# A two-layer transformer on one core: when modulation columns, head weights and query steps are issued, retimed

## The chip, the cores and the metric

One core of one Trainium2 chip. The metric is the device time of one execution in microseconds (us), median over the runs.

## The reference

```python
def reference(x, c, ctx, c_ctx, w_mod, ..., c_2, positions_2, ...):      # x: (1, 256, 2048), f32
    x = first_block(x, c, ctx, c_ctx, ...)
    return second_block(x, c_2, positions_2, ...)
# first_block, layer 0 (latent tokens and context, 256 each), layer 1 (latent tokens alone at the end):
#   shift, scale, gate = split(silu(c) @ w_mod[layer] + b_mod[layer], 3)
#   x_in = x * (1 + scale) + shift
#   layer 0: p = x_in @ a_w_in; conv branch (1024 wide) and 8 heads of attention from low-rank q and kv,
#            keys shared by context and latent; y = (concat(conv, attn) * silu(gate_p)) @ a_w_out
#   layer 1: 16 query heads of 128, 4 key/value heads, rms norm and 2-d rope on q and k,
#            softmax over 512 keys, gated, @ c_w_out
#   x = layer_norm(ALPHA * x + gate * y) * ln_g + ln_b
# second_block, layers 2 and 3:
#   shift, scale, gate = split(silu(c_2) @ w_ada[l] + b_ada[l], 3)
#   h = rms_norm(x) * (1 + scale) + shift;  p = h @ w_in[l]
#   gated linear attention, gated delta rule, differential attention; x = x + gate * (concat @ w_out[l])
```

## The kernel before, in words

Activations stay in SBUF with the 2048 features on partitions (16 blocks k of 128) and tokens along the free dimension. All wide products run over one stream of 346 weight tiles of 2048x128, numbered q through the phases `ac_in` (49 tiles, context, layer 0), `ax_in` (49, latent), `ac_out`, `ax_out` (16 each), `cc_in` (8), `cx_in` (40, layer 1), `c_out` (16), `s_in2` (60), `s_out2` (16), `s_in3`, `s_out3`. j is the tile's number in its phase. A tile goes through four engines:

- SyncE loads it (1 MB, `load`, L689) into one of 4 slots when tile q-4 is done.
- ScalarE rounds it to f32r (`upper`, L821), DVE subtracts that from the tile for the low part (`lower`, L1340). Both do this two tiles ahead (`LEAD`).
- TensorE does 3 x 16 = 48 matmuls of 128x256 (`part_of_tile`, L2232), in two halves, into PSUM bank G[q % 2].
- ScalarE (`result`, L834) or DVE reads the bank.

All other work is hung into this stream. Each engine runs its own loop over j, and a generator per phase (`mla`, `norm`, `gqa`, `mixers`) yields due slots: slot 2j is after the first half of tile j, 2j+1 after the second. `chain.upto(slot)` runs what is due. Each engine waits for the others' steps by counting semaphores whose names stand in step lists (`latent_steps`, `group_steps`), so the lists and the code must have one order.

**Modulation columns.** The products of `silu(c)` with `w_mod` and `w_ada_2` come in blocks of 256 columns. 16 blocks are done ahead of the first tile. The next 24 go over TensorE as *gemv units*: 192 loads of 256 KB (`load_gemv`, L673) into two buffers that lie in the constants, two matmul groups of k each (L2180), 8 units to a block; then ScalarE copies the rows (L860), TensorE turns them into columns in the free part of a bank G (L2135), and DVE adds the bias into `mod` (`mod_event`, `mod_store`, L1315 or L1320), which also lets the bank go (`gemv_out`). The last 56 blocks are *pool units*: 224 loads of 512 KB (`load_pool`, L682) into two buffers, multiplied and summed by GpSimd (L778 to L788), turned by TensorE (L2194), taken by DVE (`pool_out`). `gemv_units_by(q)` and `pool_units_by(q)` say how many units are loaded by tile q; a unit loaded with tile q is used at tile q - 2 of TensorE's stream, since loads run ahead. SyncE waits in `load_gemv` and `load_pool` until the buffer's last user is done, and everything behind it in its queue waits with it.

**Head weights.** The 8 heads of layer 0 run in `mla`, once in `ac_in` and once in `ax_in`, head h at slot 24 + 8h, that is in tile j = 12 + 4h. Their weights (`head_weights`, L706 and L707, 384 and 512 KB) are loaded behind the tile and the units of SyncE's turn j.

**Layer 1's queries.** In `gqa` each of 16 query heads has two units n (query blocks of 128), at `unit_slot(n)` = 27 + 3n // 2: scores `s`, maximum `nm`, exponential `e`, normalisation `p`, transposes `t`, values `v`. A head's query is scaled (`qs`), rotated by a matmul (`rot`) and roped (`rope`) ahead of its first unit.

## Time and profile before

| what | value |
|---|---|
| time, median of 3 runs | 3124.42 us (3123.89 to 3124.79) |
| the profiled execution's own time | 3124.42 us |
| its span, first to last instruction | 3122.6 us |
| TensorE busy | 2886.0 us, 92% |
| DVE, ScalarE, GpSimd busy | 54%, 38%, 46% |
| mean granted clock of TensorE | 0.948 of full |
| moved by DMA | 599.07 MB, mean 192 GB/s |

Read it with care: a busy TensorE is one whose pipelined matmuls overlap, so 92% doesn't say how near it is to its peak. What matters is where it stands still, and what ended that.

### The profile page before, as it was taken

Reading aid. Unit: us, or ns where it says so; the run is one execution under the profiler, and the core shown is the slowest. Engines: PE = TensorE matmul, PEld = TensorE weight load, DVE = VectorE, ACT = ScalarE, POOL = GpSimd, SP = SyncE. Lnnn points to the kernel's source line nnn. Section 1 sums busy time; section 2 is a strip of 40 time slices with the busy share of each in tenths; the row PEclk is TensorE's granted clock in tenths of the full one; section 3 lists DMA queues with packets and bytes.
Section 4 is the critical chain, followed back from the end, with each engine's and each line's share of the span. In section 5 each row is a group of like instructions: output and inputs, shape, how many; then the busy total and the mean of one; then the engine's idle time right before and its main releaser. Section 6 shows DMA issues by size and latency. Waiting matters only on the chain.

```text
span 3122.6 us, 51080 instructions
## 1 busy us (share of the span) xinstructions
PE 2886.0 (92%) x22147; PEld 2642.3 (85%) x22147; DVE 1686.8 (54%) x1884; ACT 1191.8 (38%) x1382; POOL 1436.8 (46%) x1071
## 2 busy tenths in 40 slices
PE   5789999999998998899999859799999798999998
PEld 3578888888887998898889859799889798898988
DVE  3343445644444656565566555664665656554654
ACT  1233344333333332334565233433453344333442
POOL 0046666965555875555237615444447553400000
PEclk9799999999999999999999979899999899899999
DMA  9998888987778986575447726555558566443554
GB/s 341 276 297 255 249 239 250 285 245 223 218 224 248 252 224 173 152 201 163 131 139 207 188 57 180 147 159 149 146 158 219 162 182 164 134 117 100 129 148 142
DMA packets 945631, 599.07 MB, mean 192 GB/s; under 512 B 21622, under 2 KB 944000, under 8 KB 944256
## 3 DMA queue, kind: packets, MB, share of 16 engines
q1 hardware_dynamic: 943616, 582.83, 66.6%
q10 hardware_dynamic: 1792, 12.97, 1.0%
q8 instruction: 175, 2.87, 0.4%
q14 instruction: 48, 0.39, 0.0%
HBM read 589.46 MB, written 6.29 MB: 191 GB/s over the span
## 4 chain that ended last, share of the span: by engine, by line
PE 79%; DVE 9%; DMA 5%; ACT 2%; issue 2%; POOL 1%; SPq 0%; DVEq 0%; ACTq 0%; POOLq 0%
PE G L2232 56%; DMA ring<-in_w_mod_dram 3%; PE A L2180 2%; DMA const<-in_w_mod_dram 2%; DVE ring_r L1340 1%; DVE S L2072 1%; ACT ring_r L821 1%; PE A L2290 1%; PE G L2310 1%; PE G L2311 1%; PE A L2288 1%; PE A L2296 1%; PE A L2293 1%; PE A L2441 1%; PE G L2421 1%
## 5 line engine op out<-in xcount | busy, mean ns | idle before, releaser
L2232 PE MATMUL G<-H_r,ring_r 128*128 128x256 f32 x10032 | 1728.8, 290 | 69.0 <-DVE S_r L1329 31.8
L2232 PEld LDWEIGHTS G<-H_r,ring_r 128*128 128x128 f32 x10032 | 1501.5, 195 | 98.9 <-issue 84.7
L778 POOL TENSOR_TENSOR ring<-ring,act_in 128x512 f32<-128x512 f32 x448 | 654.2, 1480 | 1234.5 <-DMA ring<-in_w_ada_dram 962.8
L1340 DVE TENSOR_TENSOR ring_r<-ring,ring_r 128x2048 fp32r<-128x2048 f32 x346 | 867.8, 2509 | 369.5 <-ACT ring_r L821 368.5
L2232 PE MATMUL G<-M_r,ring_r 128*128 128x256 f32 x4528 | 796.0, 286 | 11.4 <-DVE X L1566 11.4
L821 ACT ACTIVATE ring_r<-ring 128x2048 fp32r<-128x2048 f32 x346 | 661.2, 1911 | 322.7 <-DMA ring<-in_w_out_dram 94.5
L2232 PEld LDWEIGHTS G<-M_r,ring_r 128*128 128x128 f32 x4528 | 652.4, 192 | 23.7 <-issue 23.3
L2232 PE MATMUL G<-S_r,ring_r 128*128 128x256 f32 x1920 | 557.6, 290 | 0.0
L2232 PEld LDWEIGHTS G<-S_r,ring_r 128*128 128x128 f32 x1920 | 381.4, 199 | 3.4 <-issue 3.4
L781 POOL TENSOR_TENSOR ring<-ring 128x512 f32<-128x512 f32 x224 | 355.5, 1587 | 17.6
L787 POOL TENSOR_TENSOR ring<-ring 128x256 f32<-128x256 f32 x168 | 199.0, 1185 | 13.2
L788 POOL TENSOR_TENSOR mod_rows<-mod_rows,ring 128x256 f32<-128x256 f32 x168 | 182.5, 1086 | 13.2
L834 ACT ACTIVATE S<-G 128x256 f32<-128x256 f32 (+1 forms) x138 | 52.8, 382 | 315.0 <-PE G L2232 314.8
L2180 PE MATMUL A<-const,act_in 128*32 128x256 f32 x768 | 68.0, 400 | 26.9 <-DMA const<-in_w_mod_dram 26.5
L1566 DVE SCALAR_TENSOR_TENSOR X<-G,mod,X 128x256 f32<-128x256 f32 x80 | 38.5, 481 | 56.7 <-PE G L2232 56.5
L2145 PE MATMUL G<-ring,act_in 128*32 128x256 f32 x512 | 47.4, 534 | 20.6 <-DMA ring<-in_w_mod_dram 20.6
L1320 DVE TENSOR_TENSOR mod<-G,pcol 128x2 f32<-128x2 f32 (+1 forms) x46 | 7.3, 159 | 108.4 <-PE G L2194 58.4
L834 ACT ACTIVATE M<-G 128x256 f32<-128x256 f32 x72 | 27.2, 378 | 99.0 <-PE G L2232 99.0
L834 ACT ACT_TABLE_LOAD x43 | 55.2, 1283 | 22.5 <-PE G L2232 21.9
L1458 DVE TENSOR_REDUCE small<-G 128x1 f32<-128x256 f32 (+1 forms) x32 | 17.8, 558 | 81.0 <-PE G L2311 81.0
L1043 ACT ACTIVATE E<-G,small 128x512 f32<-128x512 f32 x32 | 24.9, 778 | 83.2 <-DVE small L1669 83.1
L2072 DVE SCALAR_TENSOR_TENSOR S<-M,pcol,S 128x256 f32<-128x256 f32 x72 | 53.2, 738 | 2.6
(410 smaller groups left out, 2753.3 us busy)
## 6 DMA issues: line engine op xcount, KB each, us to landing
ring<-in_w_in_dram SPq DMA_DIRECT2D x120, 1024.0 KB, 5.7
ring<-in_a_w_in_dram SPq DMA_DIRECT2D x98, 1024.0 KB, 7.4
ring<-in_w_ada_dram SPq DMA_DIRECT2D x192, 512.0 KB, 6.8
const<-in_w_mod_dram SPq DMA_DIRECT2D x192, 256.0 KB, 4.4
ring<-in_c_w_in_dram SPq DMA_DIRECT2D x48, 1024.0 KB, 5.9
ring<-in_w_mod_dram SPq DMA_DIRECT2D x16, 2048.0 KB, 18.1
ring<-in_a_w_out_dram SPq DMA_DIRECT2D x32, 1024.0 KB, 6.3
ring<-in_w_out_dram SPq DMA_DIRECT2D x32, 1024.0 KB, 5.9
```

Source lines behind the costliest of these rows:

```text
L778: g.mark(pool.tensor_tensor(w[:, i:i + 2, :], w[:, i:i + 2, :], act_in[:, k:k + 2, c:c + 1].broadcast_to((P, 2, BW)), ALU.mult))
L781: g(pool.tensor_tensor(w[:, 0:2, :], w[:, 0:2, :], w[:, 2:4, :], ALU.add))
L787: g(pool.tensor_tensor(w[:, 0, :], w[:, 0, :], w[:, 1, :], ALU.add))
L788: ins = pool.tensor_tensor(total, total, w[:, 0, :], ALU.add)
L821: act.activation(w_up(tl), w_raw(tl), ACT.Copy).then_inc(w_hi, 1)
L834: act.activation(dst, G[tl.bank][0:rows, 0:SEQ], func).then_inc(bank_free[tl.bank], 1)
L1340: v.tensor_tensor(w_low(tl), w_raw(tl), w_up(tl).bitcast(F32), ALU.subtract).then_inc(w_lo, 1)
L1566: v.scalar_tensor_tensor(out=x[:, j, :], in0=G[tl.bank][:, 0:SEQ], scalar=mod[:, gate:gate + 1], in1=x[:, j, :], op0=ALU.mult, op1=ALU.add ...
L2072: ins = v.scalar_tensor_tensor(out=CA[:, j % 2, :], in0=src, scalar=w, in1=CA[:, j % 2, :], op0=ALU.mult, op1=ALU.add)
L2145: ins = pe.matmul(G[2 * (b % 2)][o:o + 32, 0:BW], act_in[:, k, :], wide(b % 4)[:, k, :], start=(k < 4), stop=(k >= KT - 4))
L2180: ins = pe.matmul(A[3][o:o + 32, 0:BW], act_in[:, k, :], gemv_unit(m)[:, i, :], start=(k < 4), stop=(k >= KT - 4), skip_group_check=True)
L2232: ins = pe.matmul(G[tl.bank][:, 0:SEQ], w, x, start=(k == 0 and n_ == 0), stop=(k == KT - 1 and n_ == 2))
```

## The change

It retimes work; what is computed stays. Gemv units are loaded and used two tiles earlier (eight of them now fall on tile 1), pool units eight tiles earlier up to tile 97 and twelve later on. Head weights are loaded in SyncE's turn j = 14 + 4h instead of 10 + 4h. The copy of X to DRAM (`x_kept`) is issued at tile 1 instead of 5. DVE's `mod_event` in `ac_in` and `ax_in` moves behind `chain.upto(2 * j)` and `lower`. GpSimd multiplies a unit in one instruction of 128x1024 instead of two of 128x512. The quarters of the layer norm run in four adjacent half tiles instead of every second one. In `gqa` the next head is scaled, rotated and roped at the even unit only, ahead of its scores, and a squaring is due one slot later.

```diff
--- before.py
+++ after.py
@@ -103,12 +103,12 @@
 
 def gemv_units_by(q):
 
-    return min(GEMV_UNITS, 2 * max(0, q - 1))
+    return min(GEMV_UNITS, 2 * (q + 1))
 
 
 def pool_units_by(q):
 
-    first = max(0, min(q, 97) - 7)
+    first = min(q, 97) + 1
     return min(POOL_UNITS, first + 2 * max(0, q - 97) // 3)
 
 
@@ -284,19 +284,17 @@
             pe += [f"qsum{n // 8}", f"rot{hd}"]
             act += [f"qsq{n // 8}", f"qroot{n // 8}"]
             dve += [f"qms{n // 8}", f"qrs{n // 8}", f"qs{hd}", f"rope{hd}"]
-        ahead = n < 32 and (hd + 1) % 4 != 0
+        ahead = n < 32 and n % 2 == 0 and (hd + 1) % 4 != 0
+        if ahead:
+            pe += [f"rot{hd + 1}"]
+            dve += [f"qs{hd + 1}"]
         if n < 32:
             pe += [f"s{n}"]
             act += [f"e{n}"]
-            if ahead:
-                dve += [f"nm{n}", f"rope{hd + 1}", f"p{n}"] if n % 2 else [f"nm{n}", f"p{n}", f"qs{hd + 1}"]
-            else:
-                dve += [f"nm{n}", f"p{n}"]
+            dve += [f"nm{n}"] + ([f"rope{hd + 1}"] if ahead else []) + [f"p{n}"]
         if 1 <= n < 33:
             pe += [f"t{n - 1}"]
             act += [f"c{n - 1}"]
-        if ahead and n % 2:
-            pe += [f"rot{hd + 1}"]
         if n >= 2:
             pe += [f"v{n - 2}"]
             if n % 2:
@@ -724,7 +722,7 @@
                         c, part = divmod(j - 17, 4)
                         col = (CONV_W, 2 * CONV_W, 0, g0)[part] + c * P
                     load(tile_of(phase, j), wv, col)
-                    at = 2 * (j + 2) - HEAD_AT
+                    at = 2 * (j - 2) - HEAD_AT
                     if at >= 0 and at % HEAD_PITCH == 0 and at // HEAD_PITCH < MLA_H:
                         head_weights(s, at // HEAD_PITCH)
             for phase in ("ac_out", "ax_out"):
@@ -773,11 +771,7 @@
                     m = 4 * p + u
                     w = pool_unit(m)
                     pool.wait_ge(pool_full[m % 2], 16 * (m // 2 + 1))
-                    for i in (0, 2):
-                        k = 4 * u + i
-                        g.mark(pool.tensor_tensor(w[:, i:i + 2, :], w[:, i:i + 2, :],
-                                                  act_in[:, k:k + 2, c:c + 1].broadcast_to((P, 2, BW)), ALU.mult))
-                    g.settle()
+                    g(pool.tensor_tensor(w, w, act_in[:, 4 * u:4 * u + 4, c:c + 1].broadcast_to((P, 4, BW)), ALU.mult))
                     g(pool.tensor_tensor(w[:, 0:2, :], w[:, 0:2, :], w[:, 2:4, :], ALU.add))
                     if u == 0:
                         if p >= 2:
@@ -941,7 +935,7 @@
                     if j:
                         read_a(j - 1)
                     upper(q0 + j + LEAD)
-                    if s == 0 and j == 5:
+                    if s == 0 and j == 1:
                         act.wait_ge(x_c, KT)
                         act.dma_start(x_kept, X[:, :]).then_inc(x_stored, 16)
                     chain.upto(2 * j)
@@ -963,7 +957,7 @@
                 AS.done(act.activation(rstd, rstd, ACT.Sqrt), "rt")
                 if s < 2:
                     for i in range(4):
-                        yield ve + 1 + 2 * i
+                        yield ve + 2 + i
                         if s == 0:
                             round_part(X_STEPS["cc_in"] + i, quarter(HR2, i), quarter(XH, i))
                         else:
@@ -1024,14 +1018,13 @@
                 for n in range(34):
                     if n < 32 and n % 8 == 0:
                         g = n // 8
-                        yield unit_slot(n) - 3
+                        yield unit_slot(n) - 2
                         if g >= 2:
                             after_p(f"qsum{g - 2}")
                         if g == 0:
                             after_v("kd")
                         results_read(act, "cx_in", 10 + 4 * g, 11 + 4 * g)
                         AS.done(act.activation(sq_q1[g % 2], M2[:, 4 * g:4 * g + 4, :], ACT.Square), f"qsq{g}")
-                        yield unit_slot(n) - 2
                         after_v(f"qms{g}")
                         sc = small[:, 32 + 8 * (g % 2):40 + 8 * (g % 2)]
                         AS.done(act.activation(sc, sc, ACT.Sqrt), f"qroot{g}")
@@ -1495,9 +1488,9 @@
                 for j in range(A_TILES):
                     if j:
                         conv(j - 1)
-                    mod_event(q0 + j)
                     chain.upto(2 * j)
                     lower(q0 + j + LEAD)
+                    mod_event(q0 + j)
                     chain.upto(2 * j + 1)
                 conv(A_TILES - 1)
                 chain.upto(1000)
@@ -1529,7 +1522,7 @@
                 gain, shift = mod[:, 0:2 * KT], mod[:, 2 * KT:4 * KT]
                 for i in range(4):
                     if s < 2:
-                        yield ve + 1 + 2 * i
+                        yield ve + 2 + i
                     xs = quarter(x, i)
                     V(v.tensor_tensor(xs, xs, cast(rstd, (P, 4, SEQ)), ALU.mult))
                     for k in range(4 * i, 4 * i + 4):
@@ -1661,20 +1654,20 @@
                         roped_q(hd)
                     yield unit_slot(n)
                     if n < 32:
-                        ahead = (hd + 1) % 4 != 0
+                        ahead = n % 2 == 0 and (hd + 1) % 4 != 0
+                        if ahead:
+                            scaled_q(hd + 1)
                         after_p(f"s{n}")
                         c = n % 8
                         sc = 32 + 8 * (n // 8 % 2) + 4 * (n % 2) + hd % 4
                         V(v.reduce_max(small[:, c:c + 1], G[2 + n % 2][:, :], AX.X))
                         step(VS, v.scalar_tensor_tensor(out=small[:, 8 + c:9 + c], in0=small[:, c:c + 1], scalar=-1.0,
                                                         in1=small[:, sc:sc + 1], op0=ALU.mult, op1=ALU.mult), f"nm{n}")
-                        if ahead and n % 2:
+                        if ahead:
                             roped_q(hd + 1)
                         after_a(f"e{n}")
                         V(v.reciprocal(small[:, 24 + c:25 + c], small[:, 16 + c:17 + c]))
                         step(VS, v.tensor_scalar(Pm1[n % 2], Pm1[n % 2], small[:, 24 + c:25 + c], None, ALU.mult), f"p{n}")
-                        if ahead and n % 2 == 0:
-                            scaled_q(hd + 1)
 
             def gated1(j):
                 if j >= 24:
@@ -2412,6 +2405,8 @@
                         rotate_q(hd)
                     yield unit_slot(n)
                     if n < 32:
+                        if n % 2 == 0 and (hd + 1) % 4 != 0:
+                            rotate_q(hd + 1)
                         if n == 0:
                             after_v("kd")
                         if n % 2 == 0:
@@ -2427,8 +2422,6 @@
                         for c in range(4):
                             ins = pe.transpose(A[0][:, c * P:(c + 1) * P], Pm1[(n - 1) % 2][:, c * P:(c + 1) * P], ident)
                         PS.done(ins, f"t{n - 1}")
-                    if n < 32 and n % 2 and (hd + 1) % 4 != 0:
-                        rotate_q(hd + 1)
                     if n >= 2:
                         m, h_ = n - 2, (n - 2) // 2
                         after_a(f"c{m}")
```

## Rows read from the trace of the kernel before

**Rows 1.** Page: busy us of each engine; DMA busy tenths:

```profile
PE 2886.0 (92%) x22147; PEld 2642.3 (85%) x22147; DVE 1686.8 (54%) x1884; ACT 1191.8 (38%) x1382; POOL 1436.8 (46%) x1071
...
DMA  9998888987778986575447726555558566443554
```

**Rows 2.** Page: the chain that ended last, by engine and by line:

```profile
PE 79%; DVE 9%; DMA 5%; ACT 2%; issue 2%; POOL 1%; SPq 0%; DVEq 0%; ACTq 0%; POOLq 0%
...
PE G L2232 56%; DMA ring<-in_w_mod_dram 3%; PE A L2180 2%; DMA const<-in_w_mod_dram 2%; DVE ring_r L1340 1%; DVE S L2072 1%; ACT ring_r L821 1%; PE A L2290 1%; PE G L2310 1%; PE G L2311 1%; PE A L2288 1%; PE A L2296 1%; PE A L2293 1%; PE A L2441 1%; PE G L2421 1%
```

**Rows 3.** Timeline of TensorE: start, us, what, [idle before it <- releaser]:

```profile
1185.80 5.92 PE L2232 MATMUL G<-M_r,ring_r 128*128 128x256 f32 x48 [1.97 <-DVE X L1566]
...
1214.49 4.60 PE L2232 MATMUL G<-M_r,ring_r 128*128 128x256 f32 x24 [1.85 <-DVE X L1566]
...
1299.56 0.44 PE L2202 MATMUL G<-const,S 128*128 128x128 f32 x2 [3.32 <-ACT S L834]
```

**Rows 4.** Waits of TensorE: total us, times, longest us:

```profile
PE A L2180 <- DMA const<-in_w_mod_dram: 26.5, 6, 8.6
```

**Rows 5.** Timeline of SyncE, tile loads, each issued as a tile ends:

```profile
341.58 0.51 SPq L689 DMA_DIRECT2D ring<-in_a_w_in_dram  x1
...
684.76 0.37 SPq L689 DMA_DIRECT2D ring<-in_a_w_in_dram  x1
...
979.18 0.37 SPq L689 DMA_DIRECT2D ring<-in_a_w_in_dram  x1
```

**Rows 6.** Timeline of SyncE, a head's second load: start us, us:

```profile
340.12 0.94 SPq L707 DMA_DIRECT2D E<-in_a_w_kvb_dram  x1
```

**Rows 7.** Timeline of TensorE, other places:

```profile
139.22 1.77 PE L2180 MATMUL A<-const,act_in 128*32 128x256 f32 x8 [2.98 <-DMA const<-in_w_mod_dram]
...
182.67 1.82 PE L2180 MATMUL A<-const,act_in 128*32 128x256 f32 x8 [7.00 <-DMA const<-in_w_mod_dram]
...
345.23 1.08 PE L2288 MATMUL A<-E,S 128*64 128x256 f32 x4
...
1013.27 1.82 PE L2180 MATMUL A<-const,act_in 128*32 128x256 f32 x8 [8.55 <-DMA const<-in_w_mod_dram]
...
1456.02 0.60 PE L2428 MATMUL A<-const,E 128*128 128x128 f32 x4
```

**Rows 8.** L707, all 16 head loads: time to landing:

```profile
DMA to landing us min/median/max: 6.0/7.4/8.5
```

**Rows 9.** Timeline of DVE, `lower` in ac_in and ax_in:

```profile
339.08 2.66 DVE L1340 TENSOR_TENSOR ring_r<-ring,ring_r 128x2048 fp32r<-128x2048 f32 x1
...
685.13 3.38 DVE L1340 TENSOR_TENSOR ring_r<-ring,ring_r 128x2048 fp32r<-128x2048 f32 x1
...
769.22 3.38 DVE L1340 TENSOR_TENSOR ring_r<-ring,ring_r 128x2048 fp32r<-128x2048 f32 x1
...
978.74 3.13 DVE L1340 TENSOR_TENSOR ring_r<-ring,ring_r 128x2048 fp32r<-128x2048 f32 x1
```

**Rows 10.** Windows: busy (count) by engine, PEclk, DMA share, GB/s:

```profile
1299.50:1304.40 4.90, 4.84 (x28) 4.84 (x29) 4.05 (x3) 2.08 (x3) 3.19 (x2) 0.65 0.09 27
```

**Rows 11.** Timeline of SyncE, gemv loads at the start and the end:

```profile
136.27 0.88 SPq L673 DMA_DIRECT2D const<-in_w_mod_dram  x2
...
998.87 10.36 SPq L673 DMA_DIRECT2D const<-in_w_mod_dram  x2
```

**Rows 12.** Page, costliest groups: busy us, mean ns | idle before:

```profile
L778 POOL TENSOR_TENSOR ring<-ring,act_in 128x512 f32<-128x512 f32 x448 | 654.2, 1480 | 1234.5 <-DMA ring<-in_w_ada_dram 962.8
...
L1340 DVE TENSOR_TENSOR ring_r<-ring,ring_r 128x2048 fp32r<-128x2048 f32 x346 | 867.8, 2509 | 369.5 <-ACT ring_r L821 368.5
```

**Rows 13.** Timeline of GpSimd around 769 us:

```profile
769.09 1.36 POOL L781 TENSOR_TENSOR ring<-ring 128x512 f32<-128x512 f32 x1
```

**Rows 14.** Timeline of DVE in cx_in: `p` and a rope operation:

```profile
1454.15 0.76 DVE L1675 TENSOR_SCALAR E<-E,small 128x512 f32<-128x512 f32 x1
...
1457.88 0.42 DVE L1626 TENSOR_TENSOR E<-E,S 128x256 f32<-128x256 f32 x1
```

## The prediction

> **What bounds the kernel now.** I read the page first. TensorE is busy 92% of the span [rows 1], and the chain that ended last runs 79% over it, 56% on the one line that multiplies weight tiles [rows 2]. There are 346 such tiles of 48 matmuls, 5.9 us each [rows 3]. So the kernel is a stream of tiles, and whatever makes TensorE wait is added to the end; nothing later gives it back, since the stream has no slack of its own. The view of TensorE's waits gives 26.5 us for weight columns of the modulation ("gemv") that had not landed [rows 4]. Then I went through the timelines tile by tile: a load of tile q+4 is issued when tile q ends, so SyncE's L689 times mark the tile ends [rows 5], and what DVE still has to do at such a moment is what the next tile would wait for. That is how each edit is judged below.
>
> **1. Head weights asked for four tiles later** (`j + 2` to `j - 2`). Each of the 16 heads now has its two loads issued where those of the next head were. At 340.12 the second one of a later head went out [rows 6], and the previous head's first projection began at 345.23 [rows 7], 5.1 us later. Such a load takes 6.0 to 8.5 us to land, median 7.4 [rows 8]. So with the change TensorE stands in `mla` for 7.4 - 5.1 = 2.3 us per head. The heads repeat the same queue and I take 2.2 for the mean: 16 x 2.2 = 35 us (14 with the quickest landing, 54 with the slowest). Nothing hides it: what is queued behind is the rest of the head and the second half of the tile.
> A stop also costs clock. After a stop of 1.97 us the next 48 matmuls took 5.92 us, but after one of 1.85 us 24 matmuls alone took 4.60, where half of 5.92 is 2.96 [rows 3]: 1.64 more. With one out of two, 16 x 0.8 = 13 us (0 to 26). Part 1: +48, bounds +14 and +80.
>
> **2. `mod_event` behind `lower` in ac_in and ax_in.** This looks harmless and is the other large term. `mod_event` lets go the modulation columns in the PSUM bank, and TensorE waits for it (`gemv_out`, `pool_out`) at the start of the next tile. Now DVE reaches it only after `chain.upto(2j)` and after a whole `lower`. Where does DVE stand at that moment? The new schedule of gemv units (part 3) puts their column events on tiles 2, 6, 10, ..., 94 instead of 4, 8, ..., 96. In ax_in (first tile 49) that is j = 13, 17, ..., 41: exactly the tile in which `chain.upto` holds the maxima and the normalisation of two score blocks. Before, `lower` in these tiles began at 685.13 and ended at 688.51, with the tile's end at 684.76; in the last of the eight it ended at 981.87 against 979.18 [rows 5, 9]. So it ended 3.7 and 2.7 us after TensorE was through, harmless since that weight tile is due a tile later. With the event behind it, add 0.16 us for the store and an estimated 0.15 for the signal: TensorE waits 3.1 to 4.0, say 3.7 us, in eight tiles, with all its matmuls of the next tile behind that wait. Three more in the first tiles of ax_in (j = 1, 5, 6), where the chain holds the rounding of Y and the norm of the latent rows, I price alike: 11 x 3.7 = 41 us. A stop of 3.32 us in front of L2202 was followed by 4.9 us at 0.65 of full clock, that is 0.35 x 4.9 = 1.7 us lost [rows 3, 10]: 11 x 1.7 = 19 us (0 to twice that). In ac_in the event of the pool units falls in tiles 3 mod 4: there `lower` ended at 341.74 and the tile at 341.58 [rows 5, 9], so 0.2 + 0.3, and 1.2 where `lower` takes 3.38 and not 2.66: 9 x 0.7 = 6 us. Part 2: +66, bounds +40 and +88.
>
> **3. Gemv two tiles earlier, pool eight earlier, the copy of X at tile 1.** At the start TensorE must now run eight gemv units in tile 1 instead of four. They go through two buffers, so from the third on each load is issued only when TensorE has used one: SyncE got the third unit's load out at 136.27, and TensorE had its columns at 139.22, after 2.98 us [rows 7, 11]. Three such rounds instead of one, each some 3 to 4.5 us, since now the loads of tiles 2 and 3 and of pool units lie between them: +8. Those tile loads stand on SyncE behind the waits (and behind a pool load that waits for `pool_used`), but TensorE needs them only after tile 1, so they land in the same time. The 4 MB copy of X made TensorE wait 7.00 us at 182.67 [rows 7]; at tile 1 it meets the same queue, so that stop moves and does not go. 4 MB of pool units more in a stretch in which the DMA engines are 0.9 busy and more [rows 1], at some 300 GB/s: 13 us of transfer, hidden behind TensorE but for +1. I take +9 in all, bounds 0 and +18.
> At the other end it gains. X comes back (two loads of ScalarE) just while the last gemv units load: SyncE stood from 998.87 for 10.36 us, and TensorE 8.55 us [rows 7, 11], plus a slower tile. With the units over at tile 93 the wait is gone; tile 96, whose weights are in that queue too, then holds TensorE for an estimated 1 to 2 us. The wait and 2 to 3 us of slow clock after it, less that: -10, bounds -5 and -12.
>
> **4. GpSimd: one 128x1024 product for two of 128x512.** GpSimd only waits for its loads, 962.8 us for one kind, so less of its own time is worth nothing [rows 12]. But DVE and GpSimd keep each other waiting: a `lower` begun at 769.22 took 3.38 us; GpSimd's L781 held on until 770.45, 2.15 us before the `lower` ended [rows 9, 13]. `lower` takes 2509 ns on average [rows 12], so some 0.3 us of each is such a wait. Since the wait lasted until the instruction under way ended, one twice as long may be waited for twice as long. By the Trainium skill, SBUF — State Buffer, § Terms, DVE and GpSimd share a port pair that is locked for a whole instruction, and the loser blocks. By that rule, the trace agrees. From the rows: products were 654.2 of GpSimd's 1436.8 us [rows 1, 12], nearly half its time; if their part of DVE's wait doubles, `lower` grows by 0.1 us or a little more, 40 us over 346 tiles, of which the 9% of the chain on DVE [rows 2] see 4 at most, and the places of part 2 some more. +4, bounds -1 and +16.
>
> **5. Query heads scaled and rotated ahead at the even unit only.** The same instructions; DVE's rope (three of 0.42) now lies in the even unit, between the maximum and the normalisation, so `p` there ends up to 1.2 us later, less what DVE waited for the exponential anyway. It ended at 1454.91 and TensorE needed it at 1456.02 [rows 7, 14], 1.1 us. TensorE now meets the rotation ahead of the scores and waits there for `qs` with the scores behind it; DVE makes that (one short operation) at the start of the slot. So +1, bounds 0 and +6. `qsq` a slot later: ScalarE runs both slots back to back. 0.
>
> **6. Norm quarters in adjacent half tiles.** DVE does the same work, and the stops behind it (1.97 and 1.85 in ax_out, 3.32 in cc_in [rows 3]) come from its sum. Two quarters in one tile free the early banks sooner and the late ones later. 0, bounds -5 and +5.
>
> **Sum**: 48 + 66 + 9 - 10 + 4 + 1 + 0 = +118 us on the profiled execution's own 3124.42 (span 3122.6 and 1.8 around it), which is also the median of the runs shown: 3242.
>
> **Rivals.**
> A. The head weights land in time, since after each stop of part 2 the DMA queue is shorter. For it: such loads landed in 6.0 us at best [rows 8]. Against: 6.0 is still over 5.1, and the stops lie elsewhere in the head. 3242 - 48 = 3194.
> B. The event order does not bind, because DVE's chain in the shifted tiles moves with TensorE's stops. Against: the chain starts from that very tile's scores. 3242 - 60 = 3182.
> C. Contention decides: the longer products lie on `lower` just where it gates, each stop of part 2 grows by 1 us and loses twice the clock, head stops always lose it. From the bounds above +12 more in part 4, +13 in part 1, +18 in part 2: 3285. The port rule that the Trainium skill gives (part 4) is this one's ground.
> D. It gets faster. The mechanism is the one at 1013.27: the gemv columns no longer share the queue with X coming back, and that gives 10 us. It decides only if head loads land within 5.1 us and DVE reaches the event with 3 us to spare; then the start costs nothing either: 3114.
> E. No change within 0.2%: as D, and the start takes the 10 us back: 3124.
>
> **How the numbers follow.** A measurement of this kernel tells 0.2% (6 us) from no change. Chances: the sum 0.58, A 0.10, B 0.10, C 0.16, D 0.04, E 0.02. So slower 0.94, same 0.02, faster 0.04. The likeliest gives 3242; the range reaches down to B and up to C, 3180 to 3285.
>
> **What will show it.** Part 1: TensorE waiting at L2288 for the loads of a_w_qb or a_w_kvb, 16 times, some 35 us. Part 2: TensorE waiting at L2232 for DVE's `mod`, 10 or more times of 3 to 4 us in ax_in, and short ones in ac_in. Part 3: long waits at L2180 in tile 1, none near 1000 us of the old time; ac_in longer before its first head. Part 4: DVE's `lower` at 2.6 us or more on average. Parts 5 and 6: cx_in as long as before within 5 us. It would be wrong if head loads landed in 5 us, or if another wait already covered the event's place, or if clock dips after the short stops are rarer or twice as frequent as I take.

## The result and the profile after

The changed kernel took 3284.64 us (median of 4 runs, 3280.93 to 3296.34) against 3124.15 us: ratio 1.0521 [1.0493, 1.0547], that is +163 us [+154, +171] (ratio times 3124.15). Forecast was 3242, that is +118, with a range to 3285. The median of 3284.64 stands on the upper end, and the ratio on the forecast's own 3124.42 gives 3287.2, beyond it. Direction and most terms, taken one by one, held; one failed, and another was far too small. Below, every cost is worked out from the ratio in that way.

The page of the changed kernel, with the lines that answer to [rows 1], [rows 2] and [rows 12]:

```profile
PE 2937.4 (89%) x22147; PEld 2674.6 (81%) x22147; DVE 1704.7 (52%) x1884; ACT 1192.5 (36%) x1382; POOL 1384.3 (42%) x847
...
PE 72%; DVE 12%; DMA 10%; ACT 3%; issue 2%; SPq 1%; POOL 1%; DVEq 0%; ACTq 0%; POOLq 0%
...
L1333 DVE TENSOR_TENSOR ring_r<-ring,ring_r 128x2048 fp32r<-128x2048 f32 x346 | 898.3, 2597 | 422.4 <-ACT ring_r L815 421.3
L774 POOL TENSOR_TENSOR ring<-ring,act_in 128x1024 f32<-128x1024 f32 x224 | 533.5, 2382 | 1352.7 <-DMA ring<-in_w_ada_dram 1123.4
```

The profiled execution (3293.6 us, 9 above the median) has a span of 3291.8 us, 169.2 more than before. TensorE does the same 22147 matmuls; it is busy 51.4 us longer (2937.4 - 2886.0, a lower clock: 0.927 in the mean, before 0.948) and idle 117.8 us longer (354.4 - 236.6). Its waits say on what (us in all, times, longest):

```profile
PE G L2225 <- DVE mod L1308: 38.1, 8, 11.1
...
PE G L2225 <- DVE mod L1313: 23.5, 14, 4.8
...
PE A L2173 <- DMA const<-in_w_mod_dram: 20.2, 4, 6.6
...
PE A L2281 <- DMA E<-in_a_w_kvb_dram: 19.3, 8, 4.3
PE A L2281 <- DMA X<-in_a_w_kvb_dram: 18.8, 8, 3.9
PE A L2375 <- DVE E L1613: 18.2, 8, 4.9
```

L1308 and L1313 are `mod_event`'s stores, L2281 a head's first projection, L2375 the rotation of a query. Before, one wait for `mod` was there, and none of the other two kinds:

```profile
PE G L2232 <- DVE mod L1320: 1.6, 1, 1.6
```

The three causes make 61.6 - 1.6 + 38.1 + 18.2 = 116.3 us, nearly all the new idle time; the other waits changed both ways and come out level. The waits for gemv columns, 26.5 us in [rows 4], are 20.2. The head loads themselves land as before ([rows 8]):

```profile
DMA to landing us min/median/max: 6.1/7.7/8.3
```
Now the places. TensorE's timeline: three stops in tile 1 and one in tile 2, one of the stops for `mod` in ax_in, the one at the end of ax_in, one for a query:

```profile
138.92 1.75 PE L2173 MATMUL A<-const,act_in 128*32 128x256 f32 x8 [2.80 <-DMA const<-in_w_mod_dram]
147.22 1.81 PE L2173 MATMUL A<-const,act_in 128*32 128x256 f32 x8 [6.55 <-DMA const<-in_w_mod_dram]
153.84 1.82 PE L2173 MATMUL A<-const,act_in 128*32 128x256 f32 x8 [4.81 <-DMA const<-in_w_mod_dram]
...
169.89 1.83 PE L2173 MATMUL A<-const,act_in 128*32 128x256 f32 x8 [6.07 <-DMA const<-in_w_mod_dram]
...
743.93 4.47 PE L2225 MATMUL G<-M_r,ring_r 128*128 128x256 f32 x24 [4.02 <-DVE mod L1313]
...
1152.16 5.08 PE L2225 MATMUL G<-M_r,ring_r 128*128 128x256 f32 x24 [11.11 <-DVE mod L1308]
...
1567.96 0.70 PE L2375 MATMUL A<-E,const 128*128 128x256 f32 x2 [3.54 <-DVE E L1613]
```

And DVE at the last three of them:

```profile
740.36 3.35 DVE L1333 TENSOR_TENSOR ring_r<-ring,ring_r 128x2048 fp32r<-128x2048 f32 x1
743.64 0.15 DVE L1313 TENSOR_TENSOR mod<-G,pcol 128x4 f32<-128x4 f32 x1
...
1148.08 3.87 DVE L1333 TENSOR_TENSOR ring_r<-ring,ring_r 128x2048 fp32r<-128x2048 f32 x1 [11.74 <-ACT ring_r L815]
1151.87 0.15 DVE L1308 SCALAR_TENSOR_TENSOR mod<-G,pcol 128x4 f32<-128x4 f32 x1
...
1563.72 2.28 DVE L1333 TENSOR_TENSOR ring_r<-ring,ring_r 128x2048 fp32r<-128x2048 f32 x1
1565.92 1.99 DVE L1613 TENSOR_SCALAR E<-M,pcol 128x256 f32<-128x256 f32 x1
```

At 743 us a `lower` of 3.35 us stands between the chain and the event, and TensorE starts 0.14 us behind the store's end. At 1152 us `lower` itself was late: the weights of tile 96 took 17.6 us to land while X came back beside them. At 1564 us a `lower` stands ahead of the query's scaling, and the scaling, a small instruction, took 1.99 us. By phase, from the tiles' ends: ac_in +42.6 us, ax_in +91.7, cx_in +23.7, all the rest +11.

### The profile page after: what moved, and what is told of

The parts are those of the page before. It is cut to its first block, busy times and chain, and to the rows that moved or that the text cites. A ratio compares the mean times of both kernels' runs of the same rounds, so it can differ in the third digit from the quotient of the medians.

```text
span 3291.8 us, 50841 instructions
## 1 busy us (share of the span) xinstructions
PE 2937.4 (89%) x22147; PEld 2674.6 (81%) x22147; DVE 1704.7 (52%) x1884; ACT 1192.5 (36%) x1382; POOL 1384.3 (42%) x847
## 4 chain that ended last, share of the span: by engine, by line
PE 72%; DVE 12%; DMA 10%; ACT 3%; issue 2%; SPq 1%; POOL 1%; DVEq 0%; ACTq 0%; POOLq 0%
PE G L2225 50%; DVE ring_r L1333 3%; DMA ring<-in_w_mod_dram 3%; DMA X<-in_a_w_kvb_dram 2%; DMA E<-in_a_w_kvb_dram 2%; PE A L2173 1%; PE A L2281 1%; DMA const<-in_w_mod_dram 1%; PE A L2283 1%; DMA ring<-in_a_w_in_dram 1%; ACT ring_r L815 1%; DVE S L2065 1%; PE G L2303 1%; PE G L2304 1%; PE A L2289 1%
## 5 line engine op out<-in xcount | busy, mean ns | idle before, releaser
L1333 DVE TENSOR_TENSOR ring_r<-ring,ring_r 128x2048 fp32r<-128x2048 f32 x346 | 898.3, 2597 | 422.4 <-ACT ring_r L815 421.3
L774 POOL TENSOR_TENSOR ring<-ring,act_in 128x1024 f32<-128x1024 f32 x224 | 533.5, 2382 | 1352.7 <-DMA ring<-in_w_ada_dram 1123.4
L2225 PE MATMUL G<-M_r,ring_r 128*128 128x256 f32 x4528 | 818.8, 292 | 68.0 <-DVE mod L1308 38.1
L2225 PEld LDWEIGHTS G<-M_r,ring_r 128*128 128x128 f32 x4528 | 672.9, 199 | 81.2 <-DVE ring_r L1333 56.6
L775 POOL TENSOR_TENSOR ring<-ring 128x512 f32<-128x512 f32 x224 | 427.6, 1909 | 17.6
L782 POOL TENSOR_TENSOR mod_rows<-mod_rows,ring 128x256 f32<-128x256 f32 x168 | 190.2, 1132 | 13.2
L781 POOL TENSOR_TENSOR ring<-ring 128x256 f32<-128x256 f32 x168 | 181.8, 1082 | 13.2
L2173 PE MATMUL A<-const,act_in 128*32 128x256 f32 x768 | 68.7, 404 | 20.5 <-DMA const<-in_w_mod_dram 20.2
L897 ACT ACTIVATE X<-A 128x256 f32<-128x256 f32 (+1 forms) x32 | 15.8, 493 | 134.9 <-PE A L2310 134.9
```

Of the source, the lines that this page charges most:

```text
L774: g(pool.tensor_tensor(w, w, act_in[:, 4 * u:4 * u + 4, c:c + 1].broadcast_to((P, 4, BW)), ALU.mult))
L775: g(pool.tensor_tensor(w[:, 0:2, :], w[:, 0:2, :], w[:, 2:4, :], ALU.add))
L781: g(pool.tensor_tensor(w[:, 0, :], w[:, 0, :], w[:, 1, :], ALU.add))
L782: ins = pool.tensor_tensor(total, total, w[:, 0, :], ALU.add)
L1333: v.tensor_tensor(w_low(tl), w_raw(tl), w_up(tl).bitcast(F32), ALU.subtract).then_inc(w_lo, 1)
L2173: ins = pe.matmul(A[3][o:o + 32, 0:BW], act_in[:, k, :], gemv_unit(m)[:, i, :], start=(k < 4), stop=(k >= KT - 4), skip_group_check=True)
```

## The experiments

Each kernel is the one before with one or more parts of the change put in, or the changed one with one part taken out; the last candidates are other edits. Times are medians in us; before beside them in the same session; us are from the ratio.

| run | median | before | ratio, interval | us |
|---|---|---|---|---|
| head weights late | 3173.57 | 3127.26 | 1.0155 [1.0124, 1.0186] | +48 |
| event moved | 3150.11 | 3127.26 | 1.0073 [1.0047, 1.0099] | +23 |
| units retimed | 3127.03 | 3127.42 | 0.9989 [0.9974, 1.0005] | -3 |
| units and event | 3203.43 | 3127.26 | 1.0235 [1.0205, 1.0264] | +73 |
| units, event, product | 3211.16 | 3125.14 | 1.0272 [1.0247, 1.0297] | +85 |
| query order | 3146.40 | 3127.26 | 1.0058 [1.0037, 1.0079] | +18 |
| query order, scaled early | 3128.60 | 3127.42 | 1.0007 [0.9991, 1.0023] | +2 |
| product in one | 3136.64 | 3127.42 | 1.0030 [1.0012, 1.0049] | +9 |
| query order and product | 3163.02 | 3128.31 | 1.0121 [1.0104, 1.0139] | +38 |
| norm quarters | 3128.19 | 3127.42 | 0.9998 [0.9983, 1.0013] | -1 |
| changed, event back | 3211.32 | 3128.05 | 1.0268 [1.0240, 1.0296] | +84 |
| changed, head weights back | 3245.38 | 3128.05 | 1.0372 [1.0350, 1.0393] | +116 |
| changed, product back | 3262.05 | 3128.31 | 1.0425 [1.0410, 1.0440] | +133 |

### Head weights

```diff
-                    at = 2 * (j + 2) - HEAD_AT
+                    at = 2 * (j - 2) - HEAD_AT
```

> The kernel before with the head weights alone asked for four tiles later. The prediction's part 1: sixteen waits in `mla` of about 2.2 us and a clock loss behind half of them, +48 us (14 to 80), so about 3172. Rival A (the loads land in time when nothing else holds up the queue): no more than +10, 3134. The changed kernel's trace shows 38.1 us in sixteen waits of this kind; if they come from the late request alone, they are here too, at 35 to 40 us; if stops elsewhere in the head made them longer or shorter, the mean is off by a microsecond.

+48 us. TensorE's waits in that run:

```profile
PE A L2288 <- DMA X<-in_a_w_kvb_dram: 20.5, 8, 3.5
PE A L2288 <- DMA E<-in_a_w_kvb_dram: 19.9, 8, 3.3
```

Sixteen waits, 40.4 us, 2.5 each. In the changed kernel they are 38.1: 16.2 for 21.5 us in ac_in, 22.0 for 18.8 in ax_in, so the stops elsewhere in a head moved some of it and took little off the sum. Rival A is out. Put back in the changed kernel:

> The changed kernel with the head weights alone asked for as before. Additive: units with event +73, query +18, products +9 over before's 3125: 3225, so 60 below the changed kernel, of which 48 are the head weights' own and 12 a cost that they have only in company (a head of ax_in with both stops took 10.5 us more than before, where 5.6 and 2.6 were the two alone). Rival: what is left over lies elsewhere, and this is 3237.

It gives back 163 - 116 = 47 us: what it costs alone. The surplus that I looked for here lies elsewhere.

### The event and the schedule of units

```diff
-                    mod_event(q0 + j)
                     chain.upto(2 * j)
                     lower(q0 + j + LEAD)
+                    mod_event(q0 + j)
```

> The kernel before with `mod_event` alone moved behind the chain and `lower`, under the old schedule of units. The prediction's reading of part 2 is that the order only binds where the schedule puts a column event on a tile whose `lower` ends late. In the old schedule the gemv events of ax_in fall on tiles whose `lower` ends about when the tile does (698.6 to 701.1 us against a tile end of 701.0), so the waits are 0.3 to 0.5 us each: +5 to +15 us. Rival: the order itself costs, wherever the events lie: then TensorE waits 3 to 4 us at a dozen places, +50 us or more.

+23 us. The waits for `mod` in that run:

```profile
PE G L2232 <- DVE mod L1320: 15.5, 13, 3.5
...
PE G L2232 <- DVE mod L1315: 2.2, 5, 0.5
```

In the heads of ax_in they are 0.5 us or less, as expected. The expectation left out those of 3.5, 1.4 and 2.6 us in the first tiles of ax_in and 0.4 to 1.1 in each head of ac_in.

```diff
-    return min(GEMV_UNITS, 2 * max(0, q - 1))
+    return min(GEMV_UNITS, 2 * (q + 1))
...
-    first = max(0, min(q, 97) - 7)
+    first = min(q, 97) + 1
```

> The kernel before with the new schedule of gemv and pool units alone (`mod_event` first in DVE's turn, the copy of X at tile 5). The prediction's part 3: +9 for the start (0 to 18), -10 for the end of the gemv units (-5 to -12), so about -1, within 12 us of before. What the changed kernel shows so far speaks for a worse start (tile 1 ends 15.7 us later, tile 9 still 11.9) and for an end that only moves its wait: the weights of tile 96 share the queue with X coming back, so TensorE waits for them at tile 96 where it waited for gemv columns at tile 94: then +10 to +18.

-3 us, so the forecast's -1 held as a number, with luck in it. Tile 11 ends 12.8 us later and the last five tiles of ax_in take 36.9 us for 42.2. The forecast had no term for s_in3, which takes 13.9 us less. That stands clear of the scatter: in the profiles of all eight kernels with the new schedule of units it takes 532.4 to 539.8 us, in the eleven others 544.7 to 551.3. (s_in2 took 10.5 us more, but it lies between 590.6 and 604.7 in kernels with the old schedule.) The pool units end twelve tiles earlier there; that this is the reason was not tested. Both edits together:

> The kernel before with the new schedule of gemv and pool units and the moved `mod_event`, and nothing else. If the two make the waits for `mod` together, these are here as in the changed kernel: 60 us of waits for DVE's `mod` and 15 to 25 us of clock, with 8 to 12 us for the start: +75 to +95, less what the wait for X coming back gives. If the longer GpSimd products or the late head weights made them grow, it is +60 or less. The wait of 11.1 us at tile 95 should be here too, since the weights of tile 96 stand in the queue beside X coming back and `lower` of tile 96 now lies ahead of the event.

+73, where +23 and -3 make +20: the schedule puts the events on the tiles whose `lower` ends late, and only there the order is dear. Waits for `mod` of units and event, alone:

```profile
PE G L2232 <- DVE mod L1315: 35.4, 8, 9.6
...
PE G L2232 <- DVE mod L1320: 25.8, 15, 4.1
```

With the event put back in the changed kernel:

> The changed kernel with `mod_event` alone put back to the front of DVE's turn. If the parts add up as they did alone (head weights +48, units 0, query +18, products +9, norm 0), this gives 3200. If the late head weights or the longer products cost more in company, it lies above 3210. Against the changed kernel (3285) that is 75 to 85 less, where the moved event alone cost only 23 in the old schedule.

+84, so the event's order is worth 163 - 84 = 79 us there, 76 in the small kernels (73 + 3).

### The query order

> The kernel before with the new order of the query steps alone (scale, rotation and rope at the even unit, the squaring a slot later). The prediction gave +1 us (0 to 6). The changed kernel spends 23.7 us more in cx_in. New theory: the scaling stands behind `lower` in DVE's queue (2.3 us, and the scaling itself up to 2 us), TensorE now needs it at the very start of its slot and waits 2 to 5 us, eight to twelve times, with clock lost behind each: +18 to +28. Rival: the waits come from GpSimd's longer products stretching DVE in cx_in; then this kernel is within 6 us of before.

The edit is all of the change in `group_steps` and `gqa`; its core on DVE:

```diff
+                        if ahead:
+                            scaled_q(hd + 1)
                         after_p(f"s{n}")
...
-                        if ahead and n % 2 == 0:
-                            scaled_q(hd + 1)
```

+18 us; cx_in takes 369.1 us for 350.7. Then the one line `scaled_q(hd + 1)` moved:

```diff
-                    yield unit_slot(n)
-                    if n < 32:
-                        ahead = n % 2 == 0 and (hd + 1) % 4 != 0
-                        if ahead:
-                            scaled_q(hd + 1)
+                    ahead = n < 32 and n % 2 == 0 and (hd + 1) % 4 != 0
+                    if ahead:
+                        scaled_q(hd + 1)
+                    yield unit_slot(n)
+                    if n < 32:
```

> The query order of the change (as in the run with that part alone, which gave +18 us and 13.4 us of waits for the scaled query in eight places), but with DVE scaling the next head at the end of the unit before, ahead of `lower`, instead of at the start of the slot. TensorE's order is that of the change. If the place of the scaling behind `lower` makes the wait, it is gone, and the time is back within 5 us of before (cx_in within 4 us); if the rotation ahead of the scores, or the rope between maximum and normalisation, costs by itself, +10 or more stays.

+2 [-3, +7]. Scaling (L1617) and `lower` (L1337) on DVE's timeline, first with the query order:

```profile
1444.80 2.29 DVE L1337 TENSOR_TENSOR ring_r<-ring,ring_r 128x2048 fp32r<-128x2048 f32 x1 [0.82 <-ACT ring_r L819]
1447.01 1.13 DVE L1617 TENSOR_SCALAR E<-M,pcol 128x256 f32<-128x256 f32 x1
```

and with the scaling early:

```profile
1436.12 0.35 DVE L1617 TENSOR_SCALAR E<-M,pcol 128x256 f32<-128x256 f32 x1
1436.38 2.29 DVE L1337 TENSOR_TENSOR ring_r<-ring,ring_r 128x2048 fp32r<-128x2048 f32 x1
```

The eight waits for the scaled query are gone. TensorE's order, the rope between maximum and normalisation and the later squaring cost nothing that can be measured: the price was the scaling's place behind `lower` (in seven of the eight places; in the eighth, the longest, the subtraction of L1326 stood between the two). (The profile of this run took 358.5 us in cx_in in spite of it, but the profiles of runs that leave that phase alone had 347.6 to 357.1, so one profile settles little there below 9 us, and the timed runs decide.)

### The products and what they do to the others

```diff
-                    for i in (0, 2):
-                        k = 4 * u + i
-                        g.mark(pool.tensor_tensor(w[:, i:i + 2, :], w[:, i:i + 2, :],
-                                                  act_in[:, k:k + 2, c:c + 1].broadcast_to((P, 2, BW)), ALU.mult))
-                    g.settle()
+                    g(pool.tensor_tensor(w, w, act_in[:, 4 * u:4 * u + 4, c:c + 1].broadcast_to((P, 4, BW)), ALU.mult))
```

> The kernel before with GpSimd's product in one instruction of 128x1024 and nothing else. The prediction's part 4: `lower` grows by about 0.1 us a piece, +4 us (-1 to +16). In the changed kernel `lower` takes 2597 ns in the mean against 2509. If the longer product does that, this kernel's mean lies near 2600 as well and the time is +2 to +8; if the growth came from GpSimd standing elsewhere in the tile (the schedule), `lower` stays near 2510 and the time at +0.

+9 us [+4, +15]. `lower` in that run:

```profile
L1336 DVE TENSOR_TENSOR ring_r<-ring,ring_r 128x2048 fp32r<-128x2048 f32 x346 | 898.5, 2597 | 359.4 <-ACT ring_r L817 358.1
```

2597 ns, the value of the changed kernel, with no other edit (units alone: 2485). The longer product alone lengthens it. Beside the query order:

> The kernel before with the new query order and the one longer GpSimd product, and nothing else. Alone they gave +18 and +9. In the changed kernel the waits for the scaled query are 18.2 us, with the query order alone 13.4. If the longer product lengthens what TensorE now waits for (a scaling took 1.99 us beside GpSimd where it takes 0.35), the waits are 18 us here too and the time is +32 to +38; if not, 13.4 us and +27.

+38 where the two alone make 27. The same eight waits, first with the query order alone, then with the product:

```profile
PE A L2379 <- DVE E L1617: 13.4, 8, 4.2
```

```profile
PE A L2375 <- DVE E L1613: 18.0, 8, 4.9
```

A scaling takes 0.35 us at its shortest; its longest was 1.35 us with the short products, 1.99 with the long one. Four of the eight took 1.13 us with the short products and 1.99 with the long one, which is 3.4 of the 4.6 us. The timed excess of 10 us is known only to about ten, but the profiles agree: cx_in takes 374.4 to 378.2 us in the four kernels with both, 367.5 and 369.1 in the two with the query order and short products. Beside units and event, and taken out of the changed kernel:

> The kernel before with the new schedule of units, the moved `mod_event` and the longer product. Without the product it was +73. Taking the product out of the changed kernel gave back 20 us or more, alone it costs 9, and 10 more beside the query order. If the rest of its cost lies on the waits for `mod` (38 against 35 us for one kind), this is +90 to +95; if the product costs extra beside the query order alone, +80 to +84.

> The changed kernel with GpSimd's product in two instructions again. Additive: 9 below the changed kernel, 3276. If the 12 us that are open come from the longer products lying on waits that only the other parts expose (the moved event, the scaled query), it is 18 to 25 below: 3260 to 3267, and `lower` is back at 2.49 to 2.51 us.

+85 against +73 makes 12, as a time hardly more than the 9 alone. Its waits for `mod`, 69.4 us for 61.2:

```profile
PE G L2228 <- DVE mod L1311: 41.9, 8, 10.5
...
PE G L2228 <- DVE mod L1316: 27.5, 14, 4.8
```

The phases tell more. Alone the product left ax_in as it was (474.3 us for 475.4); beside units and event ax_in takes 539.4 for 524.5, 14.9 more, and taking the product out of the changed kernel makes ax_in 12.1 us shorter and cx_in 6.9. So the moved event exposes it too. Taken out of the changed kernel the product gives back 163 - 133 = 30 us. By the timed runs that is 9 alone, 10 or 11 beside the query order, 2 or 3 beside the event, and some 8 that stay open; each of these differences is known only to about ten us.

### The norm

```diff
-                        yield ve + 1 + 2 * i
+                        yield ve + 2 + i
```

> The kernel before with the norm's quarters in adjacent half tiles alone. The prediction's part 6: 0 us (-5 to +5). In the changed kernel ax_out and cc_in took 3.4 and 2.5 us more, with one wait of 8.9 us for DVE's read of X where four of 1.5 to 6.0 us stood, and one of 9.6 us in cc_in. If that is this part's doing: +5 to +9 us, in these two phases; if the other parts did it, 0.

-1 [-5, +4]. The stops become fewer and longer (14.3 us in two for DVE's X, 11.4 in four before); ax_out and cc_in took 3.9 us more in its profile, the whole none that can be measured.

### Candidates

The two schedules of units as above, and of the copy of X:

```diff
-                    if s == 0 and j == 5:
+                    if s == 0 and j == 1:
```

> A candidate made of parts of the change: the new schedule of units and the copy of X at tile 1, on the kernel before. The schedule alone came out level (+13 at the start, -9 at the end of ax_in). With the copy at tile 1 the changed kernel stood at tile 11 6 us better than the run with units and event: so 4 to 8 us faster than before; if the copy only moves its wait, level.

0.9992 [0.9973, 1.0011], level: tile 11 ended 17.3 us later than before, not earlier than with the copy at tile 5, where it was 12.8. The next three are the kernel before with other copies of X:

```diff
-                    act.dma_start(X[:, 0:4096], x_kept[:, 0:4096]).then_inc(x_back, 16)
...
+                    if phase == "ac_out" and j == 1:
+                        act.wait_ge(x_back, 16)
+                        act.dma_start(X[:, 0:4096], x_kept[:, 0:4096]).then_inc(x_back, 16)
```

> A candidate, the kernel before with one edit: of the two loads that bring X back, the one that is only used in ax_out goes out in ac_out's second tile instead of beside the last gemv units. The wait of 8.6 us at tile 94 came from gemv columns sharing the queue with 4 MB; with 2 MB it should fall to 2 to 4 us, and tile 96's weights land earlier: 5 to 8 us faster than before (0.2%). If the wait comes from the queue's first half alone, no change.

1.0000 [0.9985, 1.0015]. 7.7 us won in ax_in, 6.7 lost in ac_out: TensorE stood 4.9 us at tile 102, and the weights of tiles 102 and 103 took 12.2 and 14.1 us to land beside the 2 MB (the next expectation counts the latter as tile 104).

```diff
-                    act.dma_start(X[:, 0:4096], x_kept[:, 0:4096]).then_inc(x_back, 16)
...
+                    if phase == "ac_out" and j in (2, 5, 8, 11):
+                        i = (j - 2) // 3
+                        act.wait_ge(x_back, 16 + 16 * i)
+                        act.dma_start(X[:, 1024 * i:1024 * i + 1024], x_kept[:, 1024 * i:1024 * i + 1024]).then_inc(x_back, 16)
```

> A candidate, the kernel before with the later half of X's way back cut in four pieces of 512 KB, issued in ac_out's tiles 2, 5, 8 and 11. The run with that half as one load gained 7.7 us in ax_in and lost 6.7 in ac_out, where tile 104's weights took 14 us beside it. In pieces ac_out should stay at 92 us: 5 to 8 us faster than before. If ac_out grows anyway, level.

0.9991 [0.9981, 1.0002]: ax_in 5.8 us shorter, ac_out unchanged. Its wait where [rows 7] has 8.55:

```profile
1005.39 1.62 PE L2185 MATMUL A<-const,act_in 128*32 128x256 f32 x8 [3.65 <-DMA const<-in_w_mod_dram]
```

```diff
-                    if s == 0 and j == 5:
+                    if s == 0 and j in (2, 4, 6, 8):
+                        at = 1024 * (j - 2)
                         act.wait_ge(x_c, KT)
-                        act.dma_start(x_kept, X[:, :]).then_inc(x_stored, 16)
+                        act.dma_start(x_kept[:, at:at + 2048], X[:, at:at + 2048]).then_inc(x_stored, 16)
```

> As the candidate before, and X's way out in four pieces of 1 MB in tiles 2, 4, 6 and 8 of ac_in in place of one copy of 4 MB at tile 5. The stop of 7.0 us at tile 6 came from gemv columns behind that copy. If it goes, tile 11 ends 4 to 8 us earlier and the whole is 10 to 14 us faster than before; if the start is bound by all its transfers together, the stops only spread, and it is 5 to 8 us.

0.9986 [0.9973, 0.9999]: 3123.59 against 3128.31 us, some 4 us less. It is the lowest ratio of all kernels run here, with an interval that ends just below 1, so a gain is likely but not shown. The stop of 7.00 us at tile 6 is gone, but tile 9 took 13.07 us for 10.44. Tile 11 ends at 224.6 us for 229.2, and kernels that leave the start alone ended it anywhere from 225.4 to 230.7, so hardly any of it is shown: the stops spread, as the second expectation said, and even its 5 to 8 us did not all come.

## Why the forecast missed, point by point

| part | forecast | alone | in company |
|---|---|---|---|
| 1 head weights | +48 | +48 | +47 |
| 2 and 3 event, units, copy | +65 | +73 (without the copy) | not run |
| 4 product | +4 (-1 to +16) | +9 | +30 |
| 5 query order | +1 (0 to +6) | +18 | +28 beside the product (not taken out of the changed kernel) |
| 6 norm | 0 | -1 | not run |

**Part 5 is the step that failed.** "DVE makes that (one short operation) at the start of the slot" asked how long the scaling is, not what stands ahead of it in DVE's queue. The slot starts behind that half's `lower`, which the same text had set as the measure for `mod_event` in part 2. TensorE stood there for 13.4 us in eight places, 18.2 in the changed kernel, and the order cost 18 us for the 1 forecast, three times the bound of 6; moving the one call ahead of `lower` took the cost away. What the forecast did price was the normalisation, a step that cost nothing that can be measured.

**Part 4** had the mechanism: the rows said 0.1 us more for `lower`, it came out at 0.09 (2509 to 2597). What was undersized is what sees it. Alone it cost 9 us, and 30 in the changed kernel, where parts 2 and 5 put more of DVE's work directly ahead of TensorE. The Trainium skill, SBUF — State Buffer, § Terms, has DVE and GpSimd lock one port pair for a whole instruction; that the cost follows the instruction's length agrees: `lower` takes in the mean 2485 to 2519 ns in the runs with short products, 2577 to 2622 in those with long ones.

**Part 1** held: 40.4 us of waits alone for 35, and 8 us left over (48 - 40.4), the clock's at most, for 13.

**Part 2** held in its reading: the same order costs 23 us with the old schedule and 76 with the new. In the heads of ax_in the eight waits are 1.9 to 4.4, mean 3.9, for 3.7; the three early ones 4.8, 4.3 and 2.4.

**Part 3**: the start was 14.0 us later at tile 11 (forecast 9, bound 18). Kernels that leave the start alone ended tile 11 from 3.8 us before to 1.5 us after the kernel before did, so it is known only as 12 to 18. The 7 to 14 us that s_in3 gives back had no term. Its end missed in the changed kernel: the wait of 8.55 us did not leave but became 11.11. X's way back delays tile 96's weights, which the forecast said ("an estimated 1 to 2 us"), to 1146.1 us, and since the event of tile 94 now stands behind their `lower`, TensorE pays a tile early. Without the moved event (units retimed, alone) the last five tiles won 5.3 us (42.2 - 36.9), though tile 95 still took 12.98 us there where the two tiles behind it took 5.68, 7.3 lost and not 1 to 2; 4.1 of that is a wait for ScalarE, which reads a bank behind `upper` of tile 96. The 11.11 us are parts 2 and 3 together, which the sum had priced apart.

**Clock**: 51.4 us more busy time for the 32 forecast. In the profiles of the kernels that came out level TensorE was busy for 2881.6 to 2900.5 us, so the 51.4 is good to some ten. The cost is not the same for each stop (below).

**The range**: with part 5 at +28 beside the product (18 alone, 10 of the two together), the sum is 118 + 27 = 145 at the forecast's other terms, and the remaining 18 are part 4 (+5 alone), parts 2 and 3 (+8) and 5 within the intervals. In the table those 10 us stand in both rows, of part 4 and of part 5. Rival C's total of 3285 lies next to the measured time, but by luck: it was right that the longer products weigh more where `lower` gates (+16 in all, measured 30), but it added 13 to part 1, where nothing was missing, 18 to part 2, where 8 were, and left part 5 at +1. Rivals B, D and E are out, as TensorE waits 61.6 us for `mod`.

## What to carry over

For a step moved to "the start of a slot", list what the engine still has in its queue at that moment, and do so for every moved step, not for the one that looks large: a scaling of 0.35 to 1.35 us behind a `lower` of 2.3 made TensorE wait 0.8 to 4.2 us each time. The order of two steps has no price of its own; it has one with the schedule that decides which tile they meet, so price such edits together. An instruction that slows another engine a little is paid in full only where that engine gates the bottleneck, and other parts of the same change may put it there. A large copy beside a tight stream delays less in pieces: 2 MB at once made weights land after 12.2 and 14.1 us and ac_out 6.7 us longer, 512 KB pieces did neither; of the whole time, though, no run shows a difference between the two.

## What the runs showed of the chip

The price of a stop in clock is not the same everywhere. A head of ax_in (four tiles), the same matmuls, by stretch (us, busy and count by engine, granted clock, DMA share, GB/s); before:

```profile
743.10:785.10 42.00, 42.00 (x316) 35.51 (x316) 20.73 (x25) 15.45 (x20) 24.44 (x19) 1.00 0.77 223
```

with the late head weights, one stop of 2 us:

```profile
779.20:823.20 44.00, 42.10 (x316) 35.54 (x315) 18.96 (x25) 15.45 (x20) 24.29 (x19) 1.00 0.73 212
```

with units and event, one stop of 4 us:

```profile
883.00:930.70 47.70, 43.80 (x316) 37.03 (x316) 21.00 (x25) 15.45 (x20) 25.20 (x19) 0.96 0.67 192
```

with both, in the changed kernel with short products:

```profile
916.50:967.50 51.00, 45.01 (x316) 37.94 (x315) 18.66 (x24) 15.45 (x20) 25.64 (x20) 0.93 0.63 182
```

and the changed kernel itself, with stops of 4.2 and 3.4 us in this stretch:

```profile
832.70:885.50 52.80, 45.17 (x315) 37.71 (x315) 20.68 (x24) 15.45 (x20) 23.67 (x15) 0.94 0.61 177
```

In these rows the stop of 2 us costs 2 us and no clock. The stop of 4 costs 5.7, of which 1.8 is busy time (43.80 - 42.00). Both cost 9.0, of which 3.0 is busy time, and in the changed kernel 10.8: 3.2 busy and 7.6 idle. The seven heads from tile 65 on say the same in the mean. Before, a head takes 42.1 us, all of it busy. The late weights add 2.3 us idle and 0.1 busy, units and event 3.7 and 1.6. With both and short products it is 6.1 and 2.7, and in the changed kernel 6.6 and 3.7. So the idle times add up, and the loss of clock is more than the sum. The rule behind it is open. In ac_in, whose heads are 37.5 us long, the late weights alone cost 3.5 to 6.0 us a head at clocks of 0.92 and 0.96, but in the changed kernel six of these eight heads, with 1.4 to 3.1 us idle, kept a clock of 1.00.
